# Output projection: columns 512 to 1535 of the latents by seven block products in place of eight

## The chip, the cores and the metric

The kernel runs as one program on one core of a Trainium2 chip. The metric is the device time of one execution in microseconds (us). Of the kernel before there are three timed runs, with a median of 2282.15 us (2280.7 to 2282.3), and one profiled execution.

## The reference

One layer over 640 tokens: four tiles of 128 latent tokens and one tile of 128 context tokens, each a row of 2048 numbers in fp32. Both groups share the weights; the modulation (shift, scale, gate) differs.

```
mod  = silu(cond) @ w_ada + b_ada            # 6 x 2048 columns: shift1 scale1 gate1 shift2 scale2 gate2
h    = rmsnorm(x) * (1 + scale1) + shift1
z    = h @ w_in                              # 12 attention heads (q, k, v) and 32 S5 groups
mix  = concat([attention(z), s5(z)])         # 640 x 2048
x    = x + gate1 * (mix @ w_out)             # the output projection, 2048 x 2048
h2   = rmsnorm(x) * (1 + scale2) + shift2
x    = x + gate2 * expert_choice_ffn(h2)     # 16 experts, each 2048 x 1024 twice and 1024 x 2048
```

An expert takes 64 latent and 16 context tokens, chosen by a router on `h2`, so no expert can start before the output projection has given all of `x`.

## The kernel before, in words

Everything is fp32 and each engine has its own list of instructions, written out by hand and tied together by semaphores. Nothing reorders them: an instruction that waits holds all that stands behind it on its engine.

**Output projection.** `mixT_` holds the mixed tokens transposed: 16 blocks of 128 channels (`mix_at(k)`), each 640 tokens wide. The 2048 output columns go in four groups `n` of 512 (`BANK`), each for five token tiles `tt` (tile 4 is the context), each a sum over 16 blocks `k`. `out_tile` issues the products; a product of a 128x128 block by 128x512 weights shows as two MATMUL instructions in the trace. The weights of one `n` come in two halves of 2 MB (eight `k` each) over a ring of three regions of `work` (`w_out_ring`), loaded by SyncE (`w_out(c)`, `c = 2n + half`). For n = 1 and 2 TensorE does the first half for all five tiles and then the second half.

**Gain.** VectorE's `gain(n, tt)` takes a finished tile out of its PSUM bank: one instruction multiplies it by the gate (line 2476), one adds it into `x1`, a region of `hT_` that holds the residual (line 2478). `s_omm` counts finished tiles, `s_x1` counts gains. ScalarE's `square` sums the squares of that stretch of `x1` for the second RMSNorm.

**Late steps.** The product `silu(cond) @ w_ada` for columns 2D to 6D is done off TensorE, in 256 steps `m` of one 128x512 block (256 KB of `w_ada`) each, beside the attention and the output projection. For each step ScalarE multiplies the block by the context's numbers (line 1129) into one of two buffers, GpSimd adds that to a sum (line 2851), and VectorE multiplies by the latents' numbers and adds in PSUM (line 2424; 2415 opens and 2420 closes a sum of sixteen). The blocks lie in a ring of four. ScalarE issues the load of step m + 3 after its own work of step m and after VectorE has done step m - 1 (`late_steps`). All three engines take the steps in the same order, at places in their lists that are fixed by hand: steps 156 to 255 stand between the gains of n = 0 to 2. Two finished sums make a pair; `late_sums(j, b)` on TensorE adds a pair over the partitions, `late_row_added` on VectorE takes it on, and rows go out to `mod_d`, from where gates and shifts are read back. `late_sums(7, 4)` waits for step 255 on VectorE and on GpSimd.

**The last 512 columns.** For n = 3 TensorE does tile 0 (`last_tile(0)`), three blocks of tile 1, then `late_sums(7, 4)`, then goes on with tile 1 and the transposes of the finished rows of `x1` for the router (`turned_block`).

**Expert weights.** `piece(e, j, r)` loads 2 MB of an expert's weights into slot `r % 7` of `w_ring`; three of the seven slots are the regions of `w_out_ring`. Before the change piece 1 is issued behind the load of `x`, piece 2 behind the gates, piece 0 after the n = 2 products (`s_omm` at START+15), pieces 3 to 5 after n = 3.

## Time and profile before

| what | value |
| --- | --- |
| median of three runs | 2282.15 us |
| profiled execution, its own time | 2283.43 us |
| its span (first to last instruction) | 2281.6 us |
| TensorE busy | 2162.2 us (95%) |
| VectorE, ScalarE, GpSimd busy | 842.9, 545.3, 646.3 us |
| chain that ended last | PE 76%, DMA 18%, DVE 2% |
| out projection's products (line 1815) | 640 instructions, 282.3 us, 0.0 us idle before them |
| output projection from its first to its last product | 933.9 to 1243.7 us |
| expert products (line 2023) | from 1264.2 us to the end |

Times in the trace are microseconds from the span's start. PE is TensorE, DVE VectorE, ACT ScalarE, POOL GpSimd, SP SyncE; ACTq and SPq are the parts of an engine that issue DMAs. An engine's share of busy time is an average over stages with different limits, so each stage is read by itself: which wait ends last there.

### The profile page before, as it was taken

Reading aid. Unit: us, or ns where it says so; the run is one execution under the profiler, and the core shown is the slowest. Engines: PE = TensorE matmul, PEld = TensorE weight load, DVE = VectorE, ACT = ScalarE, POOL = GpSimd, SP = SyncE. Lnnn points to the kernel's source line nnn. Section 1 sums busy time; section 2 is a strip of 40 time slices with the busy share of each in tenths; the row PEclk is TensorE's granted clock in tenths of the full one; section 3 lists DMA queues with packets and bytes.
Section 4 is the critical chain, followed back from the end, with each engine's and each line's share of the span. In section 5 each row is a group of like instructions: output and inputs, shape, how many; then the busy total and the mean of one; then the engine's idle time right before and its main releaser. Section 6 shows DMA issues by size and latency. Waiting matters only on the chain.

```text
span 2281.6 us, 59424 instructions
## 1 busy us (share of the span) xinstructions
PE 2162.2 (95%) x25462; PEld 1484.3 (65%) x25462; DVE 842.9 (37%) x2033; ACT 545.3 (24%) x1486; POOL 646.3 (28%) x667
## 2 busy tenths in 40 slices
PE   5999999999999999999998699999999999999998
PEld 3458888777776777644444676666666666666663
DVE  4125442266766767646537111111111111111101
ACT  3001111145454545434436200000000000000000
POOL 0244774155555554447723200000000000000000
PEclk9999999999999999999999899999999999999999
DMA  9942232245444453786732999999999999999996
GB/s 370 386 107 57 58 96 61 77 144 145 138 134 140 135 147 118 248 312 208 250 116 103 356 360 414 415 414 415 414 415 413 412 417 410 399 414 414 400 410 250
DMA packets 184211, 610.11 MB, mean 267 GB/s; under 512 B 16670, under 2 KB 93176, under 8 KB 156172
## 3 DMA queue, kind: packets, MB, share of 16 engines
q1 hardware_dynamic: 151672, 552.52, 62.8%
q10 hardware_dynamic: 30644, 43.31, 6.1%
q0 software_dynamic: 1632, 10.49, 2.3%
q8 instruction: 200, 3.28, 0.6%
q14 instruction: 63, 0.52, 0.1%
HBM read 587.07 MB, written 19.20 MB: 266 GB/s over the span
## 4 chain that ended last, share of the span: by engine, by line
PE 76%; DMA 18%; DVE 2%; issue 2%; SPq 1%; ACTq 1%; ACT 1%; DVEq 0%; POOL 0%; POOLq 0%
PE PS L2023 18%; PE PS L1673 14%; PE PS L1815 12%; DMA work<-in_w_gate 10%; PE PS L2037 9%; PE PS L1495 8%; DMA mixT_<-in_w_gate 4%; PE PS L1437 3%; PE PS L1372 2%; PE PS L1667 2%; DMA hT_<-in_w_gate 1%; DMA work<-in_w_down 1%; PE PS L1399 1%; DMA work<-in_w_ada 1%; PE PS L1638 1%
## 5 line engine op out<-in xcount | busy, mean ns | idle before, releaser
L2023 PEld LDWEIGHTS PS<-hT_,work 128*64 128x64 f32 x11904 | 428.7, 140 | 111.4 <-issue 69.2
L2023 PE MATMUL PS<-hT_,work 128*64 128x80 f32 x11904 | 445.2, 236 | 42.8 <-DMA work<-in_w_gate 18.1
L2851 POOL TENSOR_TENSOR work<-work 128x512 f32<-128x512 f32 x240 | 323.1, 1346 | 275.9 <-ACT work L1129 265.5
L1815 PE MATMUL PS<-work,mixT_ 128*128 128x512 f32 x640 | 282.3, 595 | 0.0
L2928 POOL DMA_INDIRECT out_y<-mixT_,work x15 | 21.5, 1435 | 813.9 <-DVE mixT_ L2727 813.9
L1348 ACT ACTIVATE hT_<-PS 128x480 f32<-128x480 f32 x16 | 9.1, 571 | 891.0 <-PE PS L2023 891.0
L1673 PE MATMUL PS<-hT_,work 128*128 128x320 f32 x768 | 221.4, 434 | 0.0
L1495 PE MATMUL PS<-work,hT_ 128*128 128x256 f32 x960 | 212.7, 380 | 1.4 <-DMA work<-in_w_in 1.4
L1815 PEld LDWEIGHTS PS<-work,mixT_ 128*128 128x128 f32 x640 | 118.8, 190 | 141.9 <-issue 141.8
L1129 ACT ACTIVATE work<-work,cT 128x512 f32<-128x512 f32 x256 | 174.7, 716 | 126.9 <-DMA work<-in_w_ada 56.6
L1495 PEld LDWEIGHTS PS<-work,hT_ 128*128 128x128 f32 x960 | 180.4, 190 | 27.0 <-DMA work<-in_w_in 1.8
L2424 DVE SCALAR_TENSOR_TENSOR PS<-work,cT,PS 128x512 f32<-128x512 f32 x210 | 157.3, 749 | 90.4 <-DMA work<-in_w_ada 85.3
L1673 PEld LDWEIGHTS PS<-hT_,work 128*128 128x128 f32 x768 | 141.6, 190 | 58.1 <-issue 6.1
L1673 PE MATMUL PS<-work 128*128 128x320 f32 x576 | 166.1, 433 | 0.0
L2700 DVE TENSOR_TENSOR mixT_<-PS,hT_ 128x480 f32<-128x480 f32 x8 | 5.3, 657 | 364.0 <-ACT hT_ L1348 364.0
L2700 DVE TENSOR_TENSOR hT_<-PS,hT_ 128x480 f32<-128x480 f32 x8 | 5.3, 658 | 356.4 <-ACT hT_ L1348 356.4
L1673 PEld LDWEIGHTS PS<-work 128*128 128x128 f32 x576 | 106.1, 190 | 39.5
L2037 PE MATMUL PS<-work,hT_ 128*32 128x512 f32 (+1 forms) x1056 | 123.4, 595 | 0.8 <-issue 0.8
L2037 PE MATMUL PS<-work,mixT_ 128*32 128x512 f32 (+1 forms) x960 | 111.4, 595 | 0.2
L2023 PEld LDWEIGHTS PS<-hT_,mixT_ 128*64 128x64 f32 x2304 | 84.3, 142 | 24.1 <-issue 14.3
L2023 PE MATMUL PS<-hT_,mixT_ 128*64 128x80 f32 x2304 | 87.5, 238 | 10.6 <-DMA mixT_<-in_w_gate 7.1
L2023 PEld LDWEIGHTS PS<-hT_ 128*64 128x64 f32 x2176 | 76.8, 138 | 17.5 <-issue 11.9
(351 smaller groups left out, 2438.2 us busy)
## 6 DMA issues: line engine op xcount, KB each, us to landing
work<-in_w_gate SPq DMA_DIRECT2D x47, 2048.0 KB, 21.9
work<-in_w_up SPq DMA_DIRECT2D x46, 2048.0 KB, 27.4
work<-in_w_down SPq DMA_DIRECT2D x45, 2048.0 KB, 28.6
work<-in_w_in SPq DMA_DIRECT2D x80, 512.0 KB, 5.0
work<-in_w_ada SPq DMA_DIRECT2D x147, 256.0 KB, 2.8
work<-in_w_ada SPq DMA_DIRECT2D x16, 2048.0 KB, 17.2
work<-in_w_ada ACTq DMA_DIRECT2D x109, 256.0 KB, 3.2
mixT_<-in_w_up SPq DMA_DIRECT2D x10, 2048.0 KB, 25.1
```

The lines of the kernel that those rows point to most:

```text
L1129: act.activation(prod[i % 2] if k else acc_ctx[p % 3], late_ring[late_slot(m)], ACT.Identity, scale=cTv[:, 0, k:k + 1]).then_inc(s_prod, 1)
L1372: return pe.transpose(dst, src, ident[0:parts, 0:parts])
L1399: last = pe.matmul(bank(5 + part)[q:q + 32, :], cT_wide[:, k, :], w_ada_ring[n % ADA_RING][:, k % 8, :], start=(k < 4), stop=(k >= KT - 4))
L1437: last = pe.matmul(bank(tt), hT[:, k, tt * P:(tt + 1) * P], w_chunk[k // 2 % NW][:, BANK * (k % 2):BANK * (k % 2) + BANK], start=(k == 0), ...
L1495: last = pe.matmul(bank(g % 2, 256), hT[:, k, tt * P:(tt + 1) * P], w_chunk[chunk % NW][:, 256 * (k % 4):256 * (k % 4) + 256], start=(k == ...
L1667: last = pe.matmul(bank(5, P), v, p, start=(x == 0), stop=(x == len(ws) - 1))
L1673: last = pe.matmul(product_bank(b), weights[:, HD * k:HD * k + HD], tokens[:, k, :], start=(starts and k == 0), stop=(k == 7), skip_group_ ...
L1815: last = pe.matmul(bank(tt), mix_at(k)[:, tt * P:(tt + 1) * P], w_out_ring[(2 * n + k // 8) % 3][:, k % 8, :], start=(k == 0), stop=(k == ...
L2023: last = pe.matmul(hidden_at(u, f)[64 * h:64 * h + 64, :], w[:, k % 4, f // 2, f % 2, 64 * h:64 * h + 64], xsT[s][:, k, :], start=opens, s ...
L2037: last = pe.matmul(bank(3 + c)[32 * g:32 * g + n, :], actT[s][:, k, first:first + n], w[:, k % 2, col * BANK:(col + 1) * BANK], start=(k = ...
L2424: STT(acc_bank, w, c, acc_bank, ALU.mult, ALU.add).then_inc(s_lated, 1)
L2851: TT_(acc_ctx[p % 3], acc_ctx[p % 3], prod[i % 2], ALU.add).then_inc(s_padd, 1)
```

## The change

For n = 1 and 2 and the four latent tiles, the product is a 2 by 2 by 2 block product: tokens in two halves (tiles 0 and 1 "near", 2 and 3 "far"), channels `k` in two halves, columns in two groups. It is now done with seven block products and sums of the operands (Strassen's scheme in Winograd's form) instead of eight. Tile 4 keeps its plain products.

- TensorE: 18 products of eight blocks in place of 20 (`out_product`), in another order over the tiles (`PAIR`), with waits on the sums of operands (`s_summed`), on copies of half-finished results (`s_copied`) and on the reading of a bank (`s_read`).
- VectorE makes the operands: sums of token tables (`SX`, `SY`, 2048 numbers a partition, in full or in halves) and of weight regions (`B11`, `B12`, `B21`, 4096 numbers a partition). It adds results together (`first_sum`, `second_sum`), and six of the gains carry one more addition. Late steps stand elsewhere between the gains; steps 244 to 255 now stand behind all gains of n = 1 and 2.
- ScalarE copies four half-finished results from PSUM; they lie in the last 512 columns of `x1`, which are therefore loaded later, in a DMA of their own.
- SyncE: the region that held piece 1 now holds weights (`B12`), and the one that held piece 2 holds `SX` and `SY`. Pieces 0, 1 and 2 are all issued behind the gates of n = 3 and the rest of `x`. The weights of both column groups are in SBUF at once, so their loads are issued at other times.

VectorE, between `late_row_added(4)` and the first gain of n = 1. In the names, PS is PSUM; `work` rows of 128x512 with cT are late steps. Before:

```order
L2405 TENSOR_TENSOR work<-PS,work 128x512
L2424 SCALAR_TENSOR_TENSOR PS<-work,cT,PS 128x512 x4
L2420 SCALAR_TENSOR_TENSOR work<-work,cT,PS 128x512
L2415 TENSOR_SCALAR PS<-work,cT 128x512
L2424 SCALAR_TENSOR_TENSOR PS<-work,cT,PS 128x512 x5
L2476 TENSOR_TENSOR work<-PS,work 128x512
L2478 TENSOR_TENSOR hT_<-hT_,work 128x512
```

And now:

```order
L2479 TENSOR_TENSOR work<-PS,work 128x512
L2498 SCALAR_TENSOR_TENSOR PS<-work,cT,PS 128x512 x4
L2494 SCALAR_TENSOR_TENSOR work<-work,cT,PS 128x512
L2489 TENSOR_SCALAR PS<-work,cT 128x512
L2498 SCALAR_TENSOR_TENSOR PS<-work,cT,PS 128x512 x4
L2678 TENSOR_TENSOR work<-work 128x4096
L2498 SCALAR_TENSOR_TENSOR PS<-work,cT,PS 128x512 x4
L2555 TENSOR_TENSOR work<-PS,work 128x512
L2557 TENSOR_TENSOR hT_<-hT_,work 128x512
```

A subtraction over a whole region of weights (line 2678) stands among the late steps, and three more late steps stand ahead of the gain.

VectorE, the end of the stretch, up to the first row of the first gain of n = 3 (line 2528 before and 2607 now is `shifts`). Before:

```order
L2424 SCALAR_TENSOR_TENSOR PS<-work,cT,PS 128x512 x3
L2420 SCALAR_TENSOR_TENSOR work<-work,cT,PS 128x512
L2476 TENSOR_TENSOR work<-PS,work 128x512
L2478 TENSOR_TENSOR hT_<-hT_,work 128x512
L2528 COPY diag<-PS 128x32
L2476 TENSOR_TENSOR work<-PS,work 128x512
```

And now:

```order
L2553 TENSOR_TENSOR work<-PS,hT_ 128x512
L2555 TENSOR_TENSOR work<-work 128x512
L2557 TENSOR_TENSOR hT_<-hT_,work 128x512
L2607 COPY diag<-PS 128x32
L2498 SCALAR_TENSOR_TENSOR PS<-work,cT,PS 128x512 x11
L2494 SCALAR_TENSOR_TENSOR work<-work,cT,PS 128x512
L2555 TENSOR_TENSOR work<-PS,work 128x512
```

Twelve late steps now stand between the last gain of the pair and the first gain of n = 3, where four steps stood ahead of the last gain; the gain has a third instruction (line 2553).

SyncE's DMAs from the load of `x` to the expert's pieces. Before:

```order
L805 DMA hT_<-in_x 128x5x2048
L793 DMA work<-in_w_up 128x4096
L780 DMA work<-mod_rows 128x512 x4
L793 DMA work<-in_w_gate 128x4096
L773 DMA work<-in_w_out 128x8x512 x2
L780 DMA work<-mod_rows 128x512 x2
L773 DMA work<-in_w_out 128x8x512
```

And now:

```order
L814 DMA hT_<-in_x 128x5x1536
L782 DMA work<-in_w_out 128x8x512
L789 DMA work<-mod_rows 128x512 x4
L782 DMA work<-in_w_out 128x8x512 x2
L789 DMA work<-mod_rows 128x512 x2
```

The two pieces of the expert are gone from here, and a load of weights stands where the first of them stood; behind these rows come the router's weights, two loads of weights, the gates of n = 3, the rest of `x` (128x5x512) and pieces 0, 1 and 2.

```
-            piece(0, 1, 1)
+            w_out(B12, 2, 0, s_b12)
...
-            piece(0, 2, 2)
-            w_out(3)
-            w_out(4)
+            sp.wait_ge(s_wdone, WDONE + 1)
+            w_out(B21, 1, 1, s_wout[0])
+            sp.wait_ge(s_omm, START + 5)
+            w_out(B22, 2, 1, s_wout[1])
             gates(2)
-            w_out(5)
...
-            w_out(6)
+            sp.wait_ge(s_omm, START + 11)
+            w_out(B12, 3, 0, s_wout[2])
+            sp.wait_ge(s_pair, PAIRED + 7)
+            sp.wait_ge(s_summed, SUMMED + 10)
+            w_out(B11, 3, 1, s_wout[0])
             gates(3)
-            w_out(7)
+            sp.dma_start(x1[:, :, PAIR_END:D], t["x"][:, PAIR_END:D].rearrange("(t p) d -> p t d", p=P)).then_inc(s_xre, 16)
             sp.wait_ge(s_omm, START + 15)
-            piece(0, 0, 0)
+            for r in range(3):
+                piece(0, r, r)
...
+            def out_product(dst, tokens, weights, opens):
+                for k in range(8):
+                    last = pe.matmul(dst, tokens(k), weights[:, k, :], start=(opens and k == 0), stop=(k == 7),
+                                     skip_group_check=True)
+                return last
...
+                pe.wait_ge(s_copied, COPIED + i + 1)
+                out_product(bank(i), mixed(1, i), B21, False).then_inc(s_omm, 1)
...
+            pe.wait_ge(s_summed, SUMMED + 7)
+            for i in range(2):
+                pe.wait_ge(s_x1, START + 8 + i)
+                out_product(bank(4 + i), summed_tokens(SX, i), B11, True).then_inc(s_pair, 1)
...
+                if extra is not None:
+                    ch.link(TT_(buf, product, extra, ALU.add))
+                    product = buf
...
+            def subtracted(dst, a, b):
+                TT_(dst, a, b, ALU.subtract).then_inc(s_summed, 1)
...
+            subtracted(B11, B12, B11)
...
+            subtracted(B12, B22, B12)
...
+            subtracted(SX, SX, near_k[:, :, near_rows])
+            subtracted(B11, B22, B11)
+            late_steps(214, 8)
...
+                subtracted(SY[:, 4 * x:4 * x + 4], mix_quarter[2 + x][:, :, near_rows], SX[:, 4 * x:4 * x + 4])
+            subtracted(B21, B21, B11)
+            late_steps(222, 6)
...
+            for i in range(2):
+                gain(1, 2 + i, extra=first_sum[i])
+            shifts()
+            late_steps(244, 12)
+            dve.wait_ge(s_xre, 32)
```

## Rows read from the trace of the kernel before

**Rows 1.** Timeline of PE: start, us, engine, line, operation, shapes, count
```profile
1019.60 55.20 PE L1815 MATMUL PS<-work,mixT_ 128*128 128x512 f32 x128
...
1169.96 0.62 PE L1760 MATMUL PS<-work,consts 128*32 128x512 f32 x1
```

**Rows 2.** Busy time by windows: PE, PEld, DVE, ACT, POOL; granted clock, DMA share, GB/s
```profile
985.00:1012.00 27.00, 27.00 (x64) 11.97 (x63) 15.41 (x19) 9.37 (x16) 12.47 (x10) 1.00 0.82 280
...
1047.00:1060.00 13.00, 13.00 (x31) 5.70 (x30) 4.20 (x6) 4.65 (x7) 7.70 (x7) 1.00 0.97 320
...
985.00:1165.00 180.00, 180.00 (x440) 78.62 (x439) 107.21 (x150) 77.71 (x126) 120.50 (x92) 1.00 0.73 235
...
1166.00:1244.00 78.00, 77.72 (x376) 38.81 (x375) 37.85 (x126) 41.24 (x95) 21.59 (x12) 1.00 0.13 55
...
1240.00:1264.00 24.00, 8.03 (x48) 4.05 (x46) 20.72 (x85) 17.38 (x66) 13.57 (x46) 0.69 0.78 310
```

**Rows 3.** Waits of DVE from 985 to 1166: total us, times, longest
```profile
DVE PS L2424 <- DMA work<-in_w_ada: 52.4, 42, 4.0
```

**Rows 4.** Timeline of POOL: late additions
```profile
1107.07 16.12 POOL L2851 TENSOR_TENSOR work<-work 128x512 f32<-128x512 f32 x12 [0.66 <-ACT work L1129]
...
1163.81 1.27 POOL L2851 TENSOR_TENSOR work<-work 128x512 f32<-128x512 f32 x1 [4.27 <-ACT work L1129]
```

**Rows 5.** Groups of DVE by shape: count, busy us, mean ns
```profile
L2478 DVE TENSOR_TENSOR hT_<-hT_,work 128x512 f32<-128x512 f32 x20 | 20.3, 1016 | 0.7
...
L2476 DVE TENSOR_TENSOR work<-PS,work 128x512 f32<-128x512 f32 x20 | 13.7, 686 | 18.1 <-PE PS L1815 16.9 <-issue 1.0
...
L2224 DVE TENSOR_TENSOR work<-work 128x2048 f32<-128x2048 f32 x4 | 9.2, 2292 | 0.1
...
L2284 DVE TENSOR_TENSOR work<-hT_ 128x2560 f32<-128x2560 f32 x1 | 2.8, 2826 | 15.6 <-PE PS L1570 15.6
```

**Rows 6.** Timeline of DVE: a stretch of late steps and gains, without and with `columns`
```profile
1062.17 2.46 DVE L2424 SCALAR_TENSOR_TENSOR PS<-work,cT,PS 128x512 f32<-128x512 f32 x3
...
1074.12 0.74 DVE L2424 SCALAR_TENSOR_TENSOR PS<-work,cT,PS 128x512 f32<-128x512 f32 x1
...
1134.43 0.76 DVE L2424 SCALAR_TENSOR_TENSOR PS<-work,cT,PS 128x512 f32<-128x512 f32 x1 [1.59 <-DMA work<-in_w_ada]
...
1136.61 0.17 DVE L2505 COPY small<-PS 128x16 f32<-128x16 f32 x1
...
1141.71 3.35 DVE L2424 SCALAR_TENSOR_TENSOR PS<-work,cT,PS 128x512 f32<-128x512 f32 x4
...
1152.00 0.75 DVE L2424 SCALAR_TENSOR_TENSOR PS<-work,cT,PS 128x512 f32<-128x512 f32 x1 [2.36 <-DMA work<-in_w_ada]
...
1167.55 0.69 DVE L2476 TENSOR_TENSOR work<-PS,work 128x512 f32<-128x512 f32 x1 [1.82 <-PE PS L1815]
```

**Rows 7.** Timeline around 583: two additions of POOL beside a sum of DVE
```profile
583.50 3.48 POOL L2851 TENSOR_TENSOR work<-work 128x512 f32<-128x512 f32 x2 [0.99 <-ACT work L1129]
583.53 2.32 DVE L2308 TENSOR_TENSOR work<-work 128x1024 f32<-128x1024 f32 x1
```

**Rows 8.** Timeline of SP: issues of expert pieces 2 and 0
```profile
976.25 0.43 SPq L793 DMA_DIRECT2D work<-in_w_gate  x1
...
1153.53 0.33 SPq L793 DMA_DIRECT2D work<-in_w_gate  x1
```

**Rows 9.** Timeline of ACT: the last late load's issue, and the step that it feeds
```profile
1154.25 0.33 ACTq L1141 DMA_DIRECT2D work<-in_w_ada  x1
...
1162.95 0.72 ACT L1129 ACTIVATE work<-work,cT 128x512 f32<-128x512 f32 x1 [5.28 <-DMA work<-in_w_ada]
```

**Rows 10.** Chain that ended last: start, us, engine or DMA, line, count
```profile
1264.17 8.94 PE PS L2023 x179
1273.92 4.65 PE PS L2023 x128
...
1870.10 30.78 DMA work<-in_w_gate
```

More of the change, by code:

```diff
@@ new lines, in mixed, with summed_tokens @@
+            def mixed(half, tt):
+                return lambda k: mix_at(8 * half + k)[:, tt * P:(tt + 1) * P]
+            def summed_tokens(table, i):
+                return lambda k: table[:, k, i * P:(i + 1) * P]
+            w_out_landed(2, 1)
+            for i in range(2):
+                pe.wait_ge(s_x1, START + i + 1)
+                out_product(bank(i), mixed(0, i), B11, True).then_inc(s_pair, 1)
+                if i == 0:
+                    late_sums(4, 7)
+            pe.wait_ge(s_x1, START + 5)
@@ new lines, in _ @@
+            out_product(bank(4), mixed(0, 4), B11, True)
+            pe.wait_ge(s_b12, B12_AT + 16)
+            out_product(bank(5), mixed(0, 4), B12, True).then_inc(s_pair, 1)
+            w_out_landed(0, 2)
+            for i in range(2):
+                pe.wait_ge(s_copied, COPIED + i + 1)
+                out_product(bank(i), mixed(1, i), B21, False).then_inc(s_omm, 1)
+                if i == 0:
+                    late_sums(5, 7)
+            out_product(bank(4), mixed(1, 4), B21, False).then_inc(s_omm, 1)
@@ new lines, in _ @@
+            w_out_landed(1, 2)
+            out_product(bank(5), mixed(1, 4), B22, False).then_inc(s_omm, 1)
+            pe.wait_ge(s_summed, SUMMED + 4)
+            for i in range(2):
+                pe.wait_ge(s_x1, START + 6 + i)
+                out_product(bank(i), summed_tokens(SX, i), B11, True).then_inc(s_pair, 1)
+            pe.wait_ge(s_summed, SUMMED + 5)
+            for i in range(2):
+                out_product(bank(2 + i), summed_tokens(SY, i), B12, True).then_inc(s_omm, 1)
@@ new lines, in _ @@
+            pe.wait_ge(s_summed, SUMMED + 7)
+            for i in range(2):
+                pe.wait_ge(s_x1, START + 8 + i)
+                out_product(bank(4 + i), summed_tokens(SX, i), B11, True).then_inc(s_pair, 1)
+            pe.wait_ge(s_summed, SUMMED + 9)
+            for i in range(2):
+                pe.wait_ge(s_copied, COPIED + 3 + i)
+                out_product(bank(i), summed_tokens(SY, i), B22, False).then_inc(s_omm, 1)
+                if i == 0:
+                    late_sums(6, 7)
+                    pe.wait_ge(s_read, READ + 2)
+                    columns_turned()
@@ L1940, in last_tile @@
+            pe.wait_ge(s_summed, SUMMED + 10)
+            for i in range(2):
+                pe.wait_ge(s_x1, START + 10 + i)
+                out_product(bank(2 + i), mixed(1, 2 + i), B21, False).then_inc(s_omm, 1)
+            shifts_summed()
             def last_tile(tt, ks):
                 if 0 in ks:
-                    pe.wait_ge(s_x1, START + 15 + tt - 4)
+                    pe.wait_ge(s_x1, START + min(12 + tt, 15))
                 last = out_tile(3, tt, ks)
@@ new lines, in _ @@
+            dve.wait_ge(s_g1[0], 32)
+            for tt in range(TT):
+                late_steps(156 + 5 * tt, 5)
+                gain(0, tt)
+                if tt == 1:
+                    token_sums_of_the_outer()
+            late_steps(181, 6)
+            late_row_added(4, 7)
+            late_steps(187, 10)
+            dve.wait_ge(s_pair, PAIRED + 3)
+            dve.wait_ge(s_b12, B12_AT + 16)
+            subtracted(B11, B12, B11)
+            late_steps(197, 4)
+            dve.wait_ge(s_g1[1], 32)
@@ new lines, in _ @@
+            gain(1, 0)
+            late_steps(201, 2)
+            gain(1, 1)
+            late_row_added(5, 7)
+            dve.wait_ge(s_wout[1], 32)
+            dve.wait_ge(s_summed, SUMMED + 4)
+            subtracted(B12, B22, B12)
+            late_steps(203, 4)
+            gain(1, 4)
+            late_steps(207, 3)
+            dve.wait_ge(s_g1[0], 64)
+            gain(2, 4, bank_=5)
+            late_steps(210, 4)
+            dve.wait_ge(s_pair, PAIRED + 5)
+            near_k = mixT_[:, 0:8 * TOK].rearrange("p (k t) -> p k t", t=TOK)
@@ new lines, in _ @@
+            for i in range(2):
+                dve.wait_ge(s_read, READ + 1 + i)
+                ch.link(TT_(second_sum[i], first_sum[i], second_sum[i], ALU.add))
+                gain(2, 2 + i, extra=second_sum[i])
+            late_steps(228, 8)
+            for i in range(2):
+                gain(2, i, extra=first_sum[i])
+            late_row_added(6, 7)
+            columns()
+            late_steps(236, 8)
+            for i in range(2):
+                gain(1, 2 + i, extra=first_sum[i])
```

183 lines of the change are left out of this document (96 added, 87 removed).

## The prediction

> **What bounds the kernel now.** I read the busy time by windows first. From 985 to 1165 us, which is most of the changed stretch, TensorE is busy for all 180 us, and so it is nearly all the way to 1244 [rows 2]. So TensorE seems to be what a saving of products pays into. One product instruction costs 55.20 / 128 = 0.431 us [rows 1].
>
> The second view is who waits on VectorE in that stretch. It does not wait for TensorE: it waits for the loads of late steps, 52.4 us in 42 waits at line 2424 alone [rows 3]. Vector, Scalar and GpSimd take the late steps in one fixed order, with a ring of four blocks, so the steps are a stream with a pace of its own. Undisturbed it is 16.12 / 12 = 1.34 us a step, set by GpSimd's addition [rows 4]. A 2 MB load beside it slows it: from 1047 to 1060, with the DMA share at 0.97, VectorE took 6 steps in 13 us where 6 x 1.34 = 8 would do, a loss of 5 [rows 2]. The last step's addition ends at 1163.81 + 1.27 = 1165.1 [rows 4], and TensorE comes to `late_sums(7, 4)`, which needs that step, at 1169.96 [rows 1]. So the stream ends 4.9 us ahead of the point where it would hold TensorE. It is the second path, nearly as long as the first.
>
> Behind that point the order is fixed: the rest of n = 3, the router, then the experts. The experts' stage is partly held by loads (DMA waits such as the 30.78 us at 1870 stand in the chain [rows 10]), but its six prefilled pieces are in SBUF when it begins, as now, so I let it move as a whole: what `late_sums(7, 4)` loses or gains, the end loses or gains. Pieces 0 to 2 cost nothing by being later themselves: from 1166 to 1244 the DMA share is 0.13 [rows 2], and three pieces of 2.1 MB need some 20 us at the 320 GB/s of [rows 2].
>
> **Products.** 20 products of 16 instructions become 18 for n = 1 and 2, 32 instructions fewer, 32 x 0.431 = 13.8 us off TensorE's path. That is the whole gain, if TensorE never waits.
>
> **VectorE's new work.** A sum of 2560 columns took 2826 ns and one of 2048 took 2292 [rows 5], so 1.043 ns a column: 4096 columns cost 2826 + 1536 x 1.043 = 4.43 us, 1024 cost 1.22. New are four of 4096 (17.7), two of 2048 (4.6) and four of 1024 (4.9), 27.2 us together. The results need ten more of 512, at 0.686 each from the gain's first instruction, which reads PSUM as most of them do [rows 5], 6.9. The sum is 34 us. (Two of the ten read SBUF alone and may cost the 1.016 of the gain's second instruction [rows 5]; I leave that out.)
>
> Does the stream hide these 34 us, since VectorE was idle for more than that? The trace has one block of other work in it, `columns`, from 1136.61 to the next step at 1141.71, 5.1 us. The stretch with it, from the step at 1134.43 to the one at 1152.00, holds eight steps and two gains and lasts 17.57 us; the stretch from 1062.17 to 1074.12 holds the same without it and lasts 11.95 [rows 6]. The block cost 5.6 us, more than itself. That fits the code: a load is issued only when VectorE has done the step before last, so a busy VectorE lets the ring run dry. I take the cost as 34, with 0 (all hidden) as the lower end and 45 as the upper (below).
>
> **Loads moved.** Piece 2, issued at 976.25 [rows 8], stood ahead of the first late loads of the stretch; gone, it frees 2.1 MB / 280 GB/s = 7.5 us at the rate of that window [rows 2], and I take 7 off the stream. The load of weights that fell at 1047 comes earlier: 5 off. The two loads of n = 3's weights remain, but start while VectorE is busy with operands, so I take half their loss as hidden, 2 x 2.5 = 5 off. Each of these could also give nothing.
>
> **The tail.** On SyncE the gates of n = 3, the rest of `x` and pieces 0 to 2 now wait for the last gain of the pair, some 8 MB issued just as steps 244 to 255 begin. Before, one piece was issued at 1153.53 [rows 8]; the late load issued behind it at 1154.25 fed its step at 1162.95 [rows 9], 8.7 us later. Now three of the twelve steps have their blocks and nine loads come in three rounds: 3 x 8.7 = 26 us where 12 x 1.34 = 16 would do, 10 more. It could be 0 if the small loads slip through, and 20 if they stand behind all 8 MB.
>
> **The sum.** The stream ends 34 - 7 - 5 - 5 + 10 = 27 us later. Less the 4.9 us that it had to spare, TensorE passes `late_sums(7, 4)` 22.1 us later than now; it will have its part of n = 1 and 2 done before and stand idle. What is queued behind that wait on TensorE is everything: tile 1 of n = 3, the transposes, the router. Idle time also costs clock: from 1240 to 1264, with TensorE busy for 8 of 24 us, the granted clock averaged 0.69, so part of it was at the lower level of 1.2 GHz [rows 2], and the first 179 instructions after it took 8.94 us where 179 x 4.65 / 128 = 6.5 is the rate just after [rows 10]; 2.4 more. That is 24.5 us on the profiled execution's 2283.4, and on the median of the runs, which lies 1.3 lower, 2282.2 + 24.5 = **2307 us**.
>
> **A rule that makes it worse.** At 583.50 two additions of GpSimd took 3.48 us together where one takes 1.27, and VectorE's sum of 1024 columns from SBUF beside them 2.32 where it needs 1.22 [rows 7]: each held the other up. No row shows how long a sum of 4096 holds GpSimd. If for all its 4.43 us, the two additions for which ScalarE can have prepared blocks, 2 x 1.34 = 2.7 us, come behind each of the four instead of beside it: 10.7 more, 45 in place of 34.
>
> The Trainium skill's page "SBUF — State Buffer", section "SBUF: two separate sides", says that VectorE with two SBUF inputs and GpSimd share a port pair that is locked for a whole instruction while the other blocks fully; [rows 7] agree as far as 1024 columns go. By that rule the sum is 10.7 us more, about 2318; by the rows alone it is 2307.
>
> **Rivals.**
> 1. *The lock decides* (2318): as just worked out. For it speaks [rows 7]; against it, that GpSimd is busy for only 120.5 of 180 us [rows 2] and may catch up. Chance 0.24.
> 2. *Not slower: the operands are hidden, and TensorE stays the bound.* VectorE is busy for 107 of the 180 us [rows 2]; 34 more fit into its 73 idle ones. If blocks land ahead of it, it takes them in a row at about 0.8 us (four in 3.35 us [rows 6]) and makes up 0.5 us on each of the four in the ring, 2 per block of work. The rival holds from the point where the stream ends no later than the 4.9 us that it can spare: the 34 must shrink to about 12. Then the end moves with TensorE, by -13.8 at best; with a few waits for copies and for the read bank, each a few us, 2270 to 2279. Against it stands the 5.6 us for `columns`. Chance 0.13.
> 3. *No change*: the same, with waits that just eat the 13.8. Chance 0.06.
> 4. *The tail alone is worse*: 20 instead of 10, and none of the 17 us given back by moved loads, 24.5 + 27 = 51, about 2334. Chance 0.06. *Pieces late for the first expert* is a part of it: they have over 60 us from the last gain to the first expert.
>
> **How the numbers follow.** 0.51 for the forecast, whose own range is 2296 to 2313. No change is within 0.2% of the median, 4.6 us, about what a measurement of this kernel can tell. Slower by more: 0.51 + 0.24 + 0.06 = 0.81; within: 0.06; faster by more: 0.13. The range from 2280 to 2322 leaves out most of the faster case and the worst tail, somewhat under 2 in 10.
>
> **What would show it.** In the profile after, the changed stretch has 288 product instructions and no slower ones, so about 13.8 us less of busy TensorE there. TensorE should have a gap of 20 us or more just before `late_sums(7, 4)`, ended by VectorE or GpSimd with step 255, at 1190 or later. The sums of 4096 columns should last about 4.4 us; over 5 would be the lock. The last twelve late steps should stand at over 2 us each, with loads of `w_ada` as their releaser. If the gap isn't there and n = 3 begins near 1140, the step "the 34 us cost what they last" is wrong; if the steps between the sums run at 0.8 us without waits, the ring recovered more than `columns` shows. If the first expert starts 20 to 25 us later but the end doesn't, it is wrong that the experts' stage moves as a whole.

## The result and the profile after

The changed kernel takes 2309.36 us (median of 4 runs, 2303.43 to 2310.67). The kernel before takes 2281.43 beside it (4 runs, 2280.56 to 2282.3). The ratio is 1.0116, with a 95% interval of 1.0103 to 1.0128: slower. The prediction was 2307, in a range of 2280 to 2322. The profiled execution took 2309.32 us with a span of 2307.5, so 25.9 more than the profiled execution before.

TensorE has less to do, as the change means it to. The page's line of busy time, after:

```profile
PE 2149.7 (93%) x25430; PEld 1475.9 (64%) x25430; DVE 885.3 (38%) x2053; ACT 547.8 (24%) x1490; POOL 666.6 (29%) x667
```

That is 32 instructions and 12.5 us less than before (2162.2 us). Its timeline through the changed stretch answers [rows 1] (start, us, engine, line, operation, count; in brackets the idle time just before and what ended it):

```profile
1029.29 14.00 PE L1960 MATMUL PS<-work,mixT_ 128*128 128x512 f32 x32 [2.61 <-DVE hT_ L2557]
...
1044.27 7.11 PE L1960 MATMUL PS<-work,mixT_ 128*128 128x512 f32 x16 [0.98 <-ACT hT_ L1225]
...
1144.36 0.41 PE L1901 MATMUL PS<-shift,consts 128*128 128x32 f32 x2 [0.75 <-DVE shift L2595]
1144.61 16.55 PE L1851 MATMUL PS<-work,mixT_ 128*128 128x512 f32 x38
1195.46 1.03 PE L1796 MATMUL PS<-work,consts 128*32 128x512 f32 x1 [34.30 <-POOL work L2984]
...
1197.32 1.13 PE L1408 MATMUL PS<-consts,hT_ 128*128 128x128 f32 x4
```

The 16.55 us block is `last_tile(0)` and three blocks of tile 1, both before and after. Before, it began like this:

```profile
1153.48 16.55 PE L1815 MATMUL PS<-work,mixT_ 128*128 128x512 f32 x38
```

TensorE comes to it 8.9 us earlier now (1144.61), and would have come earlier still but for 4.3 us of short waits. Then it stands idle for 34.30 us at `late_sums(7, 4)` until GpSimd has added step 255. It passes that point at 1195.46, where [rows 1] have 1169.96: 25.5 us later. The gain on TensorE was real and was given away at one wait.

VectorE's timeline at the end of the stream shows why step 255 is late:

```profile
1159.44 0.18 DVE L2607 COPY diag<-PS 128x32 f32<-128x32 f32 x1
1159.54 2.46 DVE L2498 SCALAR_TENSOR_TENSOR PS<-work,cT,PS 128x512 f32<-128x512 f32 x3
1169.11 0.76 DVE L2498 SCALAR_TENSOR_TENSOR PS<-work,cT,PS 128x512 f32<-128x512 f32 x1 [7.10 <-DMA work<-in_w_ada]
1171.44 0.75 DVE L2498 SCALAR_TENSOR_TENSOR PS<-work,cT,PS 128x512 f32<-128x512 f32 x1 [1.58 <-DMA work<-in_w_ada]
1177.01 0.76 DVE L2498 SCALAR_TENSOR_TENSOR PS<-work,cT,PS 128x512 f32<-128x512 f32 x1 [4.81 <-DMA work<-in_w_ada]
1182.59 0.76 DVE L2498 SCALAR_TENSOR_TENSOR PS<-work,cT,PS 128x512 f32<-128x512 f32 x1 [4.83 <-DMA work<-in_w_ada]
1187.37 2.47 DVE L2498 SCALAR_TENSOR_TENSOR PS<-work,cT,PS 128x512 f32<-128x512 f32 x3 [4.02 <-DMA work<-in_w_ada]
...
1191.95 0.69 DVE L2555 TENSOR_TENSOR work<-PS,work 128x512 f32<-128x512 f32 x1
```

Step 244 starts at 1159.54, behind the last gain and `shifts`. Before, it was the first of the four at 1141.71 [rows 6], so it is 17.8 us later. The twelve steps to the gain of n = 3 then take 32.4 us; three have their blocks, and most of the others wait for loads. Before, the same twelve steps, with two gains among them, took 22.0 us; this row was their last:

```profile
1162.95 0.75 DVE L2420 SCALAR_TENSOR_TENSOR work<-work,cT,PS 128x512 f32<-128x512 f32 x1 [6.50 <-DMA work<-in_w_ada]
```

GpSimd's last additions follow VectorE's last step, and their end, 1195.20, is the end of TensorE's gap:

```profile
1188.23 6.97 POOL L2984 TENSOR_TENSOR work<-work 128x512 f32<-128x512 f32 x5 [3.52 <-ACT work L1143]
```

The DMA issues from 1155 to 1195 us give the price of such a load (count, KB each, median us from issue to landing; the nine of `w_ada` range from 2.6 to 15.8):

```profile
work<-in_w_gate SPq DMA_DIRECT2D x2, 2048.0 KB, 20.4
work<-in_w_ada ACTq DMA_DIRECT2D x9, 256.0 KB, 9.6
work<-in_w_up SPq DMA_DIRECT2D x1, 2048.0 KB, 20.6
hT_<-in_x SPq DMA_DIRECT2D x1, 1280.0 KB, 10.6
```

### The profile page after: what moved, and what is told of

Same layout as the page of the kernel before. It is cut to its first block, busy times and chain, and to the rows that moved or that the text cites. A ratio compares the mean times of both kernels' runs of the same rounds, so it can differ in the third digit from the quotient of the medians.

```text
span 2307.5 us, 59400 instructions
## 1 busy us (share of the span) xinstructions
PE 2149.7 (93%) x25430; PEld 1475.9 (64%) x25430; DVE 885.3 (38%) x2053; ACT 547.8 (24%) x1490; POOL 666.6 (29%) x667
## 4 chain that ended last, share of the span: by engine, by line
PE 68%; DMA 21%; DVE 5%; issue 2%; ACTq 1%; SPq 1%; ACT 1%; POOL 1%; DVEq 0%; POOLq 0%
PE PS L2097 17%; PE PS L1709 14%; DMA work<-in_w_gate 11%; PE PS L2111 9%; PE PS L1531 8%; DMA work<-in_w_ada 4%; DMA mixT_<-in_w_gate 3%; PE PS L1851 3%; PE PS L1473 3%; PE PS L1408 2%; PE PS L1960 2%; PE PS L1703 2%; DMA work<-in_w_down 1%; DMA hT_<-in_w_gate 1%; PE PS L1435 1%
## 5 line engine op out<-in xcount | busy, mean ns | idle before, releaser
L2984 POOL TENSOR_TENSOR work<-work 128x512 f32<-128x512 f32 x240 | 343.5, 1431 | 286.3 <-ACT work L1143 275.4
L1531 PEld LDWEIGHTS PS<-work,hT_ 128*128 128x128 f32 x960 | 180.5, 190 | 26.3 <-DMA work<-in_w_in 1.3
L1851 PE MATMUL PS<-work,mixT_ 128*128 128x512 f32 x320 | 144.0, 597 | 0.0
L1851 PEld LDWEIGHTS PS<-work,mixT_ 128*128 128x128 f32 x320 | 58.6, 191 | 64.7 <-issue 64.7
## 6 DMA issues: line engine op xcount, KB each, us to landing
work<-in_w_ada SPq DMA_DIRECT2D x16, 2048.0 KB, 17.2
mixT_<-in_w_up SPq DMA_DIRECT2D x10, 2048.0 KB, 26.3
```

The costliest lines, as they stand in the source:

```text
L1531: last = pe.matmul(bank(g % 2, 256), hT[:, k, tt * P:(tt + 1) * P], w_chunk[chunk % NW][:, 256 * (k % 4):256 * (k % 4) + 256], start=(k == ...
L1851: last = pe.matmul(bank(tt), mix_at(k)[:, tt * P:(tt + 1) * P], w_of[n][k // 8][:, k % 8, :], start=(k == 0), stop=(k == HEADS - 1 if n == ...
L2984: TT_(acc_ctx[p % 3], acc_ctx[p % 3], prod[i % 2], ALU.add).then_inc(s_padd, 1)
```

## The experiments

The question was no longer whether the late steps hold TensorE, which the trace shows, but what makes them late: the sums on VectorE, the lock of the prediction's first rival, the loads, or the order of the instructions. A ratio is always to the kernel before, run beside the experiment on the same chip. The medians of that kernel lie between 2281.4 and 2283.9 us in these runs, so medians of two experiments compare to about 2 us at best.

**Pieces held** (e1). SyncE issues pieces 0 to 2 only after step 255.

```diff
             sp.wait_ge(s_omm, START + 15)
+            sp.wait_ge(s_lated, LATE_ALL)
             for r in range(3):
```

> The changed kernel, but expert pieces 0 to 2 are issued only when the last late step is done on VectorE. Theory: after the pair's last gain the stream of late steps is held by the 6 MB that are issued ahead of its last nine loads (in the changed kernel steps 244 to 255 take from 1159.5 to 1191.9, 32 us, where 12 x 1.34 = 16 would do). Without them the twelve steps take 16 to 21 us (the gates and the rest of x, 1.8 MB, stay), late_sums(7, 4) comes near 1180 in place of 1195.5, and the time is 2293 to 2298 us. Rival (the stream is late because GpSimd and VectorE are full, whatever the loads do): 2305 to 2310. The first expert does not miss the pieces in either case.

Measured: 2299.94 us (2299.0 to 2304.12), ratio 1.0076 (1.0056 to 1.0095). VectorE:

```profile
1163.16 2.46 DVE L2499 SCALAR_TENSOR_TENSOR PS<-work,cT,PS 128x512 f32<-128x512 f32 x3
1172.69 0.76 DVE L2499 SCALAR_TENSOR_TENSOR PS<-work,cT,PS 128x512 f32<-128x512 f32 x1 [7.06 <-DMA work<-in_w_ada]
...
1182.70 0.69 DVE L2556 TENSOR_TENSOR work<-PS,work 128x512 f32<-128x512 f32 x1
```

The last twelve steps take 19.5 us in place of 32.4: the pieces' part of the tail is 12.9 us. The one long wait that is left (7.06 us) comes behind the gates of n = 3 and the rest of `x`, which are issued at the same moment. TensorE then passes `late_sums(7, 4)` at 1186.19 and loses some of it again:

```profile
1186.19 1.03 PE L1797 MATMUL PS<-work,consts 128*32 128x512 f32 x1 [21.46 <-POOL work L2985]
...
1197.18 0.63 PE L1929 MATMUL PS<-work 128*16 128x128 f32 x8 [4.71 <-ACT work L1273]
```

The second wait is for ScalarE's first evacuation, which needs the row of pair 7 sent out; that small DMA now stands beside the pieces. So the time came out 2 us above the expected range: the pieces were moved from one small transfer to the next. (The profiled execution, 2304.12 us, is the slowest of the four; its step 244 starts 3.6 us later than in the changed kernel.)

**Small sums** (e2). Seven of the ten operand sums work on one element in place of 4096, 2048 or 1024; the operands of the products are then not the true ones.

```diff
-            def subtracted(dst, a, b):
+            def subtracted(dst, a, b, n=None):
+                if n:
+                    dst, a, b = (x[:, 0:1, 0:n] for x in (dst, a, b))
...
-            subtracted(B11, B12, B11)
+            subtracted(B11, B12, B11, 1)
```

> The changed kernel, but seven of the ten sums of operands, 22.4 us of VectorE by length (all four of 4096 columns, one of 2048, two of 1024), cover a single element a partition; the products then use other operands. Theory (the sums' time goes into the stream one to one): the stream is 22 us earlier until TensorE's own end of the pair, which comes at about 1141, holds the last gains; step 244 starts near 1143 in place of 1159.5, the last twelve steps still take about 30 us behind the pieces, late_sums(7, 4) comes near 1178, and the time is 2290 to 2297 us. Rival (the sums are hidden in VectorE's waits for loads, and the tail is all of the loss): 2305 to 2310, step 244 still near 1158.

Measured: 2306.02 us (2304.09 to 2311.34), ratio 1.0111 (1.0087 to 1.0135). The theory missed: some 22 us of work taken away gave 3.3 us by the medians, 1 us by the ratios, and the two ratios' intervals overlap, so it may be nothing. VectorE:

```profile
1087.89 0.16 DVE L2680 TENSOR_TENSOR work<-work,mixT_ 128x1 f32<-128x1 f32 x1 [6.50 <-PE PS L1960]
...
1101.62 1.09 DVE L2680 TENSOR_TENSOR work<-mixT_,work 128x1 f32<-128x1 f32 x2 [4.25 <-PE PS L1960]
...
1115.36 0.69 DVE L2736 TENSOR_TENSOR hT_<-PS,hT_ 128x512 f32<-128x512 f32 x1 [2.75 <-PE PS L1960]
...
1156.09 2.46 DVE L2498 SCALAR_TENSOR_TENSOR PS<-work,cT,PS 128x512 f32<-128x512 f32 x3
```

Where the sums stood, VectorE now waits 13.5 us for TensorE's products (line 1960), since a sum may overwrite a region only once the products with it are done, and a gain needs its tile. From 1040 to 1160 it waits 13.8 us more for TensorE than in the changed kernel, and 6.7 us more for loads. The late steps behind these waits are held too: step 244 starts at 1156.09, only 3.5 us earlier, and the last twelve steps with their loads are as slow as ever. The rival's numbers came out (2305 to 2310, step 244 near 1158), but its reason, waits for loads, is the smaller part.

**Sums twice** (e8). The same seven sums, each done two times; the operands are again not the true ones.

```diff
+            def twice(dst, a, b):
+                ch.link(TT_(dst, a, b, ALU.subtract))
+                subtracted(dst, a, b)
...
-            subtracted(B11, B12, B11)
+            twice(B11, B12, B11)
```

> The changed kernel, with each of the seven sums that were cut to one element in the earlier run done twice instead (the operands are then not the products' true ones): about 22 us more on VectorE by the sums alone, up to 29 by what they last in the trace. Theory: VectorE and TensorE are about level in the changed stretch; taking sums away gave little since VectorE then waited for TensorE, but adding finds no cover: the stream and the end go back by 15 to 29 us, 2322 to 2338. Rival (the sums are hidden beside the stream's waits for its loads, in both directions): 2309 to 2316.

Measured: 2334.99 us (2333.84 to 2336.21), ratio 1.023 (1.0215 to 1.0246), so 25.6 us above the changed kernel by the medians. The first doings (line 2681) by shape (count, busy us, mean ns):

```profile
L2681 DVE TENSOR_TENSOR work<-work 128x4096 f32<-128x4096 f32 x4 | 20.8, 5212 | 0.0
...
L2681 DVE TENSOR_TENSOR work<-mixT_,work 128x1024 f32<-128x1024 f32 x2 | 3.5, 1766 | 0.0
...
L2681 DVE TENSOR_TENSOR work<-work,mixT_ 128x2048 f32<-128x2048 f32 x1 | 2.9, 2925 | 0.0
```

They are busy for 27.2 us, and nearly all of it reaches the end. With the run before it this says: in the changed stretch VectorE and TensorE are about level. Work taken off VectorE turns mostly into waits for TensorE, work put on it has no cover.

**Sums from PSUM** (e3). Each sum reads its second input from a PSUM bank, so that only one input is in SBUF (the operands are not the true ones; a few waits on the sums are added).

```diff
             def subtracted(dst, a, b):
-                TT_(dst, a, b, ALU.subtract).then_inc(s_summed, 1)
+                from_psum = bank(6)[:, 0:dst.shape[2]].unsqueeze(1).to_broadcast([P, dst.shape[1], dst.shape[2]])
+                TT_(dst, a, from_psum, ALU.subtract).then_inc(s_summed, 1)
```

> The changed kernel with the ten sums of operands at full length, but with their second input read from a PSUM bank in place of SBUF, so the operands are others. Where GpSimd's additions are held up by sums with two inputs in SBUF (in the changed kernel two additions beside a sum of 4096 columns took 7.48 us, and the sum 5.49 in place of 4.43), they should now run beside them: sums near 4.4 us, additions near 1.3. Theory (VectorE's own time is what the stream pays, the lock only moves waits): step 244 at most 5 us earlier, time 2303 to 2310 us. Rival (the lock is a price of its own, 10 us or more): step 244 10 us earlier or more, 2292 to 2300 us.

Measured: 2304.44 us (2303.6 to 2305.55), ratio 1.0098 (1.0078 to 1.0117). The sums of 4096 by shape, in the changed kernel and in this one:

```profile
L2678 DVE TENSOR_TENSOR work<-work 128x4096 f32<-128x4096 f32 x4 | 21.3, 5314 | 0.0
```
```profile
L2679 DVE TENSOR_TENSOR work<-work,PS 128x4096 f32<-128x4096 f32 x4 | 17.7, 4414 | 0.1
```

GpSimd's additions beside the first sums and in the middle of the stretch, in the changed kernel and in this one:

```profile
1049.26 29.99 POOL L2984 TENSOR_TENSOR work<-work 128x512 f32<-128x512 f32 x15 [0.79 <-ACT work L1143]
...
1088.29 7.48 POOL L2984 TENSOR_TENSOR work<-work 128x512 f32<-128x512 f32 x2 [2.69 <-ACT work L1143]
```
```profile
1048.35 6.70 POOL L2994 TENSOR_TENSOR work<-work 128x512 f32<-128x512 f32 x5 [1.19 <-ACT work L1143]
...
1087.06 2.63 POOL L2994 TENSOR_TENSOR work<-work 128x512 f32<-128x512 f32 x2 [1.41 <-ACT work L1143]
```

An addition takes 1.31 to 1.34 us here, where the fifteen took 2.0 each and a pair 7.48. So the lock is there for the whole length of a sum, and it goes when one input is in PSUM. Step 244 starts 4.3 us earlier than in the changed kernel, and TensorE passes `late_sums(7, 4)` 4.3 us earlier (1191.19):

```profile
1155.20 2.46 DVE L2498 SCALAR_TENSOR_TENSOR PS<-work,cT,PS 128x512 f32<-128x512 f32 x3
```

The medians lie 4.9 us apart, the ratios 4.1. So the lock's price in the end is 4 to 5 us as measured, as the theory had it. The two ratios' intervals overlap (1.0078 to 1.0117 and 1.0103 to 1.0128); taken together they leave room from nothing to some 9 us.

**Before, with pieces late** (e4). The kernel before, with pieces 1 and 2 issued where piece 0 was.

```diff
-            piece(0, 1, 1)
...
-            piece(0, 2, 2)
...
-            piece(0, 0, 0)
+            for r in range(3):
+                piece(0, r, r)
```

> The kernel before with one thing of the change: pieces 0, 1 and 2 are all issued where piece 0 was, behind the n = 2 products. Theory: TensorE is the bound there and the experts do not miss the pieces; the stream of late steps gets 7 us at its start, where piece 2 stood, and loses some at its end, within the 4.9 us that it has to spare or a little over; 2278 to 2285 us. Rival (the later pieces are themselves the loss, through the last late load behind 6 MB or through the first expert): 2290 us or more.

Measured: 2282.66 us (10 runs, 2278.55 to 2285.5), ratio 1.0001 (0.999 to 1.0012). Pieces moved late cost nothing where no late steps stand behind them: with the order of before, the load of one late step was left to issue at that moment. What the stream gains at the start without piece 2 does not last. The step ahead of the first gain comes 6.8 us earlier (988.58 against 995.40), but then VectorE stands at a step that closes a sum, for a `late_sums` on TensorE:

```profile
1019.22 0.75 DVE L2419 SCALAR_TENSOR_TENSOR work<-work,cT,PS 128x512 f32<-128x512 f32 x1 [10.35 <-PE PS L1760]
```

Step 244 starts at 1141.12, only 0.6 us earlier than before.

**The stream first** (e5). Steps 244 to 255 stand ahead of the pair's last two gains on VectorE and ScalarE.

```diff
             late_steps(236, 8)
+            late_steps(244, 12)
             for i in range(2):
                 gain(1, 2 + i, extra=first_sum[i])
             shifts()
-            late_steps(244, 12)
```

> The changed kernel, with steps 244 to 255 ahead of the pair's last two gains on VectorE and on ScalarE; nothing else moves. Since SyncE's gates of n = 3 wait for the last gain, the 8 MB now go out behind the stream by themselves. Theory (the order makes the stream late: its last twelve steps stand behind two gains that wait for TensorE and beside the 8 MB those gains set free): steps 236 to 255 run on from 1147 at about 1.34 us, the last ends near 1174, the two gains near 1180, and TensorE passes late_sums(7, 4) at 1177 to 1182 instead of 1195.5. Part of it is lost again: gates, rest of x and pieces are issued only near 1180, the gain of tile 0 of n = 3 comes near 1187, and the row of pair 7, on which the first evacuation waits, stands behind it and behind the pieces; so TensorE may wait up to 12 us more at the transposes. 2293 to 2306. Rival (the stream is slow there in any order, since its loads are): step 255 stays at 1187 or later and the time at 2305 to 2312.

Measured: 2299.07 us (2298.78 to 2308.09), ratio 1.0073 (1.0058 to 1.0089). VectorE's first and last of the twelve steps, then TensorE:

```profile
1158.33 1.61 DVE L2498 SCALAR_TENSOR_TENSOR PS<-work,cT,PS 128x512 f32<-128x512 f32 x2 [0.60 <-DMA work<-in_w_ada]
...
1172.38 0.75 DVE L2494 SCALAR_TENSOR_TENSOR work<-work,cT,PS 128x512 f32<-128x512 f32 x1 [0.72 <-DMA work<-in_w_ada]
```

```profile
1178.96 1.06 PE L1796 MATMUL PS<-work,consts 128*32 128x512 f32 x1 [14.92 <-DVE hT_ L2557]
...
1197.59 0.63 PE L1928 MATMUL PS<-work 128*16 128x128 f32 x8 [11.20 <-ACT work L1272]
```

The twelve steps take 14.8 us in place of 32.4, though step 244 starts only 1.2 us earlier: it is their place, behind the gains and beside the 8 MB which these set free, that made them slow. `late_sums(7, 4)` comes at 1178.96, as the theory had it, and what it waits for is now the last gain. The 11.20 us behind it is the wait for the row of pair 7: on VectorE that row stands behind a wait of 9.36 us for the rest of `x`, and its own small DMA then goes out beside the pieces. The profiled execution took 2308.1 us, 9 more than the other three; what differed in those no trace here shows.

**The stream first, pieces held** (e6). As e5; pieces 0 to 2 wait for the rows of pair 7 (`s_late_out` at 256), and VectorE and ScalarE take that row ahead of the first gain of n = 3.

```diff
             sp.wait_ge(s_omm, START + 15)
+            sp.wait_ge(s_late_out, 256)
...
-            gain(3, 0)
             late_row_added(7, 4)
+            gain(3, 0)
...
-            rooted(0, pair=7)
+            late_pair_out(7)
+            rooted(0)
```

> As the run with the stream first, and two things more: pieces 0 to 2 wait until the rows of pair 7 are out, and the row of pair 7 is added and sent ahead of the first gain of n = 3 on VectorE and ScalarE. Theory: TensorE passes late_sums(7, 4) near 1180 as there, and the wait for the first evacuation shrinks to 2 to 5 us: 2288 to 2296. Rival (what is late then is the gain of tile 0, whose gates and x are issued only after the last gain): no more than 2 us below the run with the stream first.

Measured: 2297.21 us (2293.33 to 2300.57), ratio 1.0066 (1.005 to 1.0082): 1.9 us below e5 by the medians, with overlapping intervals, and within the rival's bound. The row did not get earlier, since two waits for gates and `x` stood ahead of it on VectorE and stayed there:

```profile
1184.11 0.69 DVE L2481 TENSOR_TENSOR work<-PS,work 128x512 f32<-128x512 f32 x1 [9.30 <-DMA hT_<-in_x]
```

**Products ahead** (e7). As e6; TensorE does all of tile 1 ahead of `late_sums(7, 4)`, and two blocks of products between transposed blocks.

```diff
-            for tt in range(1, 4):
-                for s in range(5):
-                    i = 5 * (tt - 1) + s
-                    last_tile(tt, range(3 * s, 3 * s + 3))
-                    if i == 0:
-                        pe.wait_ge(s_x1, START + 15)
-                        late_sums(7, 4)
+            last_tile(1, range(16))
+            pe.wait_ge(s_x1, START + 15)
+            late_sums(7, 4)
+            for i in range(15):
+                last_tile(2 + i // 8, range(2 * i % 16, 2 * i % 16 + 2))
+                turned_block(i)
```

> As the run before it, and on TensorE the whole of tile 1 of n = 3 ahead of late_sums(7, 4), where three blocks of it stood, and tiles 2 and 3 in pairs of blocks between the transposes. So there are 11 us of work in the gap of some 15. Theory (the time lost is TensorE's idle time before late_sums(7, 4), and nothing behind it is late by itself): 2274 to 2285, level with the kernel before or up to 0.4% faster, since TensorE has 12.5 us less to do. Rival (the router's chain on VectorE and ScalarE, which starts with late_sums(7, 4), sets the end whatever TensorE has done): under half of the 11 us come back, 2286 to 2296.

Measured: 2288.63 us (7 runs, 2286.48 to 2292.65), ratio 1.0029 (1.0018 to 1.0041): 8.6 us below e6, and above the expected range by 3.6. That is inside the rival's 2286 to 2296, but its condition, under half of the 11 us, does not hold. TensorE:

```profile
1174.57 0.62 PE L1798 MATMUL PS<-work,consts 128*32 128x512 f32 x1 [3.76 <-DVE hT_ L2557]
...
1175.70 3.50 PE L1853 MATMUL PS<-work,mixT_ 128*128 128x512 f32 x4
...
1188.85 0.63 PE L1930 MATMUL PS<-work 128*16 128x128 f32 x8 [6.99 <-ACT work L1273]
```

TensorE's idle time ahead of `late_sums(7, 4)` falls from 13.35 us in e6 to 3.76, 9.6 us, and 8.6 of it come back in the end: the router's chain does not hold the end by itself. Two gaps are left.

**The row early** (e9), **the row between** (e10), **evacuations first** (e11). e9 takes out TensorE's wait for the last gain and puts the row ahead of the two waits on VectorE; e10 puts the row between the two last gains; e11 is e9 with three evacuations ahead of tile 0's squares on ScalarE, and four more blocks of products ahead of the third transposed block.

```diff
# e9
-            pe.wait_ge(s_x1, START + 15)
             late_sums(7, 4)
...
             late_row_added(7, 4)
+            dve.wait_ge(s_xre, 32)
+            dve.wait_ge(s_g1[1], 64)
             gain(3, 0)
# e10
             gain(1, 2, extra=first_sum[0])
+            late_row_added(7, 4)
             gain(1, 3, extra=first_sum[1])
# e11
+            evacuated(0)
+            evacuated(1)
+            evacuated(2)
             rooted(0)
             x1_out(0)
```

> As the run with products ahead, where two gaps were left on TensorE: 3.76 us before late_sums(7, 4), ended by the pair's last gain, and 6.99 us before the first logits of the router, since the row of pair 7 stood on VectorE behind a wait for gates and x of n = 3 (9.31 us). Here late_sums(7, 4) waits for its late steps alone, and the row stands ahead of that wait. Theory (idle time of TensorE behind late_sums(7, 4) goes into the end one to one, and the experts' stage moves as a whole): both gaps and the slow matmuls behind them go, 9 to 13 us, 2276 to 2281 and so up to 0.3% faster than the kernel before. Rival (the gain of tile 0 of n = 3, which still waits for the loads issued at the last gain, is late next and holds the fourth transposed block): half of it, 2282 to 2286.

> As the run with the row early, with the row of pair 7 added and sent between the pair's last two gains. Theory: the row goes out 2 to 3 us sooner and the first evacuation with it, the last gain 1 us later: 0 to 2 us below the run with the row early, 2275 to 2280. Rival: VectorE waits there for TensorE's sums and the last gain, its gates and x come later by as much: 1 to 3 us above it.

> As the run with the row early. There ScalarE had the row out at 1172.4, but stood 10.12 us at the squares of tile 0 of n = 3, which wait for the gain that waits for gates and x, and the first evacuations stood behind it on ScalarE: TensorE had 10.59 us of idle time in place of 6.99. Here the first three evacuations stand ahead of those squares, and TensorE has four more blocks of products of tile 2 ahead of the third transposed block. Theory (that one place on ScalarE kept the gap): the gap falls to 0 to 3 us and the end with it, 2276 to 2281. Rival (the router's chain on VectorE behind the gain of tile 0 sets the end now, so TensorE's gap only moves to the place before the first expert): 2284 to 2288.

Measured: e9 2287.67 us (11 runs), ratio 1.003 (1.002 to 1.0041); e10 2291.65 (9 runs), 1.0042 (1.0028 to 1.0056); e11 2287.12 (11 runs), 1.0022 (1.0013 to 1.0031). None is faster than the kernel before, all three are above the theory's ranges, and the intervals of all three overlap that of e7. e9 is above its rival's range too. e10 lies 4.0 us above e9 by the medians and 2.7 by the ratios, near its rival's 1 to 3. e11 is inside its rival's range, but its gap did not move to the place before the first expert, where TensorE waits 4.88 us, as before (4.85). In e9 VectorE had the row ready at once, but ScalarE stood ahead of its evacuations:

```profile
1172.38 1.05 ACTq L1170 DMA_DIRECT2D mod_rows<-work  x2
1182.53 0.63 ACT L1213 ACTIVATE mixT_<-hT_ 128x512 f32<-128x512 f32 x1 [10.12 <-DVE hT_ L2556]
```

In e11 that was mended, and its trace shows what is left on TensorE:

```profile
1029.35 15.47 PE L1962 MATMUL PS<-work,mixT_ 128*128 128x512 f32 x32 [6.45 <-DVE hT_ L2558]
...
1173.74 0.59 PE L1798 MATMUL PS<-work,consts 128*32 128x512 f32 x1 [1.20 <-issue]
...
1183.76 0.63 PE L1930 MATMUL PS<-work 128*16 128x128 f32 x8 [4.37 <-ACT work L1273]
...
1220.36 0.28 PE L1410 MATMUL PS<-consts,work 128*16 128x128 f32 x1 [1.68 <-ACT work L1273]
1228.76 0.63 PE L1930 MATMUL PS<-work 128*16 128x128 f32 x8 [3.46 <-ACT work L1273]
```

The five waits are 17.2 us. The kernel before has none of them, and TensorE's busy time is 11.8 us shorter in e11 (2150.4 us): the difference is 5.4, and the span is 4.3 longer (2285.9).

**The outer sums later** (e12). As e11, with the three token sums of the outer blocks behind the last gain of n = 0, and tile 0's squares behind the second evacuation.

```diff
                 gain(0, tt)
-                if tt == 1:
-                    token_sums_of_the_outer()
+            token_sums_of_the_outer()
```

> As the run with evacuations first; its trace has three gaps left on TensorE: 6.45 us at 1029, where tile 4 of n = 1 waits for the last gain of n = 0, behind which VectorE has the three token sums (7.8 us) of the outer blocks; 4.37 us before the first logits; and 3.46 us at 1228.76, since tile 0's squares now stand behind the third evacuation on ScalarE. Here the three token sums stand behind the last gain of n = 0, and those squares behind the second evacuation. Theory (TensorE's idle time goes to the end one to one): two of the three gaps go, 6 to 10 us, 2277 to 2281. Rival (the late steps, not TensorE, set the pace there, so the time saved at 1029 is waited for at late_sums(7, 4) again): 2283 to 2287.

Measured: 2289.91 us (6 runs, 2288.89 to 2292.17), ratio 1.003 (1.0018 to 1.0042): no gain. The wait at 1029 shrinks to 1.94 us, and others come in its place, on VectorE and on TensorE:

```profile
1021.38 0.75 DVE L2495 SCALAR_TENSOR_TENSOR work<-work,cT,PS 128x512 f32<-128x512 f32 x1 [9.36 <-PE PS L1799]
```
```profile
1050.01 8.56 PE L1962 MATMUL PS<-work,mixT_ 128*128 128x512 f32 x16 [5.75 <-ACT hT_ L1226]
```

The late steps ran ahead until one had to close a sum into a buffer that `late_sums(4, 7)` on TensorE had still to read, and that stands behind the pair's first product. The rival was near the truth, with another place for the wait.

## Why the time came out right, and which steps did not

- *13.8 us of products off TensorE.* Right: 8.9 us earlier at n = 3 and 4.3 us of waits on the way make 13.2.
- *The late steps are the second path and become the first.* Right: a gap of 34.30 us, where 20 or more was asked for, ended by GpSimd with step 255 at 1195.46.
- *Seven us from piece 2.* Right where it begins and not shown where it was used: the step ahead of the first gain came at 995.40 before and at 988.40 now, and at 988.58 in e4. But in e4 a wait for TensorE took it back, and step 244 came only 0.6 us earlier. The two other moved loads, 5 us each, were not measured by themselves.
- *"I take the cost as 34", one to one.* This step failed. The new work was 42.4 us by VectorE's busy time (885.3 against 842.9), the ten sums 36.0 of it in place of 27.2. Step 244 is 17.8 us late, where 34 - 7 - 5 - 5 makes 17, but not for that reason: with seven of the sums gone it is only 3.5 us earlier. The last wait for TensorE then ends at 1115.36, and from there VectorE's list up to step 244 takes some 40 us, as it does in the changed kernel. `columns` [rows 6] was taken as the price of any block of work; it is a price only while VectorE is what is waited for. In the other direction it does hold (25.6 us for 27.2). The rival "operands hidden" was right that VectorE has room, and wrong that the stream could use it.
- *The tail, 26 us.* Mis-sized: 32.4. The prediction had nine loads in three rounds of 8.7 us. The loads took a median of 9.6, but up to 15.8, and the five that ended the long waits landed 2.3 to 5.6 us apart. The pieces are 12.9 of the tail (e1), the gates and the rest of `x` most of what is left over 16. But 16 was the wrong figure to set it against, since the same twelve steps took 22.0 before. So they grew by 10.4, near the 10 in the sum.
- *The sum at* `late_sums(7, 4)`*, 22.1.* Measured 25.5. Step 244 gives 17.8 and the twelve steps 10.4. GpSimd's last addition ends 3.3 us after VectorE's last step where it was 1.4 before, 1.9 more. Of the 4.9 us to spare 0.3 are left, so 4.6 come off.
- *The clock, 2.4 us.* Too much. The eight sums after the gap took 1.03 to 1.06 us each against 0.62 before [rows 1], and the second transposed block came 5.44 us after the first of them against 4.16: 1.3 us. In the window from 1165 to 1200 the granted clock averaged 0.52, which is the lower of the two levels, 1.2 GHz, nearly throughout; but there was almost nothing to run at it.
- *The lock.* A sum of 4096 lasted 5.31 us, over the 5 that was named as the sign of the lock. The Trainium skill's page "SBUF — State Buffer", section "SBUF: two separate sides", states that a VectorE instruction with two SBUF inputs and a GpSimd instruction that reads SBUF shut each other out, whichever comes first, for the whole length of the instruction. This trace agrees: two additions beside such a sum took 7.48 us, and 2.63 when one input was in PSUM. The 10.7 us that the rival gave the lock did not reach the end, only 4 to 5 as measured. The sign told that the lock was there, not that it decided.
- *The experts' stage moves as a whole.* Right. The transposes are 26.4 us later, SyncE's pieces 3 to 5 (1270.72 against 1244.30) 26.4, the first expert 26.3 (1290.44 against 1264.17 [rows 10]), and the span 25.9.

So the path, the wait and the stage that moves with it were right, and that the time of 2307 lay 2 us from the measured one is in part luck. The 17 for step 244 came from a price that does not hold and from a gain of 7 us that a wait for TensorE took back in e4, and the 10 for the tail from two lengths that were each some 6 us too short. What each of the two other moved loads was worth stays open.

## What to carry to other kernels

Before pricing new work on an engine with idle time, look at what stands behind it in that engine's list and at what the engine would wait for if the work were not there; test it both ways, as work taken away and as work doubled, since two engines that are level answer differently. A small load on a second path must not be issued at the same moment as megabytes of prefetch: hold the prefetch until the small transfers have landed, and not just the first kind of them. Taking out one wait in a tightly tied order mostly shows the next; here 22 us of 28 came back, over five kernels and nearly all of it in the first three (e5 to e7), and the rest stayed spread over five waits.

## What the runs showed of the hardware that was not expected

- GpSimd was held for about as long as VectorE's instruction lasted: two additions beside a sum of 4096 numbers a partition took 7.48 us, 2.63 when that sum's second input lay in PSUM. The sum itself fell from 5.31 to 4.41 us.
- A load of 256 KB issued beside 8 MB on another queue took a median of 9.6 us. With the pieces held, a wait of 7.06 us behind 1.8 MB was left.
- In e7, soon after an idle gap of just 3.76 us, four of TensorE's products took 3.50 us, where the next four took 1.88. The granted clock averaged 0.54 from 1176 to 1179, near the lower level of 1.2 GHz, and 1.00 from 1179 to 1182. The 2.61 us gap at 1029 in the changed kernel was followed by 32 products in 14.00 us, 0.44 each, with no such loss.
